# Rotating query tokens on GpSimd, and two sets of PSUM banks for the prologue's maxima, in a float32 attention kernel

**Trace summary.** One profiled execution on the slowest core, in us unless ns is written; L12 is line 12 of the kernel. 1 busy time (PEld: TensorE's weight loads), 2 busy tenths in 40 slices (PEclk: granted clock), 3 DMA queues, 4 the chain that ended last, 5 costly groups with the idle time before them and its releaser, 6 DMA issues.

```text
span 3248.9 us, 43718 instructions
## 1 busy us (share of the span) xinstructions
PE 3053.8 (94%) x17193; PEld 2920.4 (90%) x17193; DVE 1478.2 (45%) x1856; ACT 1009.9 (31%) x1447; POOL 852.4 (26%) x509
## 2 busy tenths in 40 slices
PE   7999998999999999887999999999889999999999
PEld 7999998999999999886777787777789999999999
DVE  1654545555445555744566565665433222222222
ACT  2211213111111112222766677766422111111111
POOL 0121111221121211120544456545311112121211
PEclk6999998999999999886999999999989999999999
DMA  5222220222112221120000000000211111111112
GB/s 196 67 78 93 75 90 33 78 85 72 64 65 89 79 71 58 59 73 6 8 7 2 7 5 7 8 6 1 88 35 33 46 39 40 44 45 39 39 45 78
DMA packets 45532, 166.60 MB, mean 51 GB/s; under 512 B 5792, under 2 KB 7456, under 8 KB 45216
## 3 DMA queue, kind: packets, MB, share of 16 engines
q1 hardware_dynamic: 44912, 160.89, 14.2%
q10 hardware_dynamic: 560, 4.87, 0.4%
HBM read 156.15 MB, written 9.58 MB: 51 GB/s over the span
## 4 chain that ended last, share of the span: by engine, by line
PE 49%; issue 33%; POOL 12%; DVE 3%; ACT 2%; POOLq 0%; DVEq 0%; ACTq 0%
PE ps L845 48%; POOL p_lo L475 10%; POOL w_lo L459 2%; DVE tmp L1353 1%; DVE hid_lo L1358 1%; ACT hid_hi L594 1%; ACT tmp L591 1%; DVE x L1324 0%; DVE ps L1241 0%; PE ps L941 0%; ACT tmp L539 0%; PE ps L935 0%; DVE tmp L1265 0%; ACT p L767 0%; POOLq L474 0%
## 5 line engine op out<-in xcount | busy, mean ns | idle before, releaser
L459 POOL TENSOR_TENSOR w_lo<-w_raw,w_hi 128x1024 fp32r<-128x1024 f32 (+2 forms) x190 | 462.5, 2434 | 1978.0 <-ACT w_hi L532 1978.0
L845 PE MATMUL ps<-h_hi,w_hi 128*128 128x384 f32 x2640 | 607.4, 338 | 49.7 <-DVE h_lo L1305 24.8
L845 PE MATMUL ps<-h_lo,w_hi 128*128 128x384 f32 x2640 | 604.3, 336 | 0.0
L845 PE MATMUL ps<-h_hi,w_lo 128*128 128x384 f32 x2640 | 603.5, 336 | 0.0
L845 PEld LDWEIGHTS ps<-h_hi,w_hi 128*128 128x128 f32 x2640 | 474.4, 190 | 54.1 <-issue 43.7
L532 ACT ACTIVATE w_hi<-w_raw 128x1024 fp32r<-128x1024 f32 (+2 forms) x190 | 194.6, 1025 | 984.3 <-PE ps L845 912.1
L475 POOL TENSOR_TENSOR p_lo<-p,p_hi 128x512 fp32r<-128x512 f32 (+1 forms) x304 | 381.7, 1270 | 375.9 <-ACT p_hi L769 372.5
L845 PEld LDWEIGHTS ps<-h_lo,w_hi 128*128 128x128 f32 x2640 | 475.2, 190 | 0.0
L845 PEld LDWEIGHTS ps<-h_hi,w_lo 128*128 128x128 f32 x2640 | 474.5, 189 | 0.0
L1324 DVE SCALAR_TENSOR_TENSOR x<-ps,mod,x 128x256 f32<-128x256 f32 (+5 forms) x432 | 240.1, 612 | 480.2 <-PE ps L845 478.6
L845 PE MATMUL ps<-hid_hi,w_hi 128*128 128x384 f32 x1536 | 350.4, 335 | 9.7 <-DVE hid_lo L1358 9.6
(11 more groups left out here) (135 smaller groups left out, 3567.1 us busy)
## 6 DMA issues: line engine op xcount, KB each, us to landing
w_raw<-in_wall_dram SPq DMA_DIRECT2D x174, 512.0 KB, 3.7
mod_raw<-in_mod_rows_dram SPq DMA_DIRECT2D x80, 512.0 KB, 3.5
mod_first<-in_mod_cols_dram SPq DMA_DIRECT2D x16, 512.0 KB, 15.0
x<-in_x_t_dram SPq DMA_DIRECT2D x8, 576.0 KB, 7.4
x_spill<-x ACTq DMA_DIRECT2D x1, 4608.0 KB, 15.3
x<-x_spill SPq DMA_DIRECT2D x1, 4608.0 KB, 13.5
out_dram<-x SPq DMA_DIRECT2D x8, 576.0 KB, 2.8
w_raw<-in_wall_dram SPq DMA_DIRECT2D x8, 416.0 KB, 3.1
```

The lines of the kernel that those rows point to most:

```text
L459: pool.tensor_tensor(w_lo[s][:, 0:words], w_raw[s][:, 0:words], w_hi[s][:, 0:words].bitcast(F32), ALU.subtract).then_inc(w_lo_done, 1)
L845: ins = pe.matmul(out, lhs[a], rhs[b](cols), start=first and n == 0, stop=last and n == 2)
```

**Starting point.**

- time, median of 3 runs (lowest to highest): 3251.74 us (3251.46 to 3254.78)
- the profiled execution's time, its span: 3250.7 us, 3248.9 us
- mean granted TensorE clock: 0.959
- busy: TensorE, VectorE, ScalarE, GpSimd: 94%, 45%, 31%, 26%
- prologue of the attention with its maxima: about 1462 to 1513 us of the span
- one pair in the steady state: 99.1 us, TensorE busy 91.2 us of it
- row maxima (VectorE, 144 in all): 178.1 us busy, 155.5 us idle before them

**Task.**

```python
def rope_tail(x, row, col):
    return jnp.concatenate([x[..., :QK_NOPE], axial_rope(x[..., QK_NOPE:], row, col)], axis=-1)

def mla_latent(h, ctx_ckv, ctx_kpe, P, j):
    row, col = grid_positions(h.shape[1])
    q = rope_tail(mla_queries(h, ...), row, col)     # normalised queries, rotated tail
    ckv, kpe = mla_latent_kv(h, P['mla_w_dkv'][j], P['mla_kv_norm_g'][j])
    k, v = mla_expand(ckv, kpe, P['mla_w_ukv'][j], P['mla_kn_g'][j])   # rmsnorm over 96 elements
    k = rope_tail(k, row, col)
    kc, vc = mla_expand(ctx_ckv, ctx_kpe, P['mla_w_ukv'][j], P['mla_kn_g'][j])
    o = block_attention(q, jnp.concatenate([k, kc], axis=1), jnp.concatenate([v, vc], axis=1))
    return o @ P['mla_w_o'][j]
```

**Modification.** The rotation of the query tails (four operations for each of two heads) is taken from VectorE, where it stood after the sums of the first two key units, and given to GpSimd, which starts it when ScalarE has squared the fifth query unit: in the prologue ahead of its next weight block, in a pair after the third `p_lo`. A new semaphore holds the scaling of the queries back until the rotation is done. In the prologue the maxima tiles use two sets of banks in turn, 0 to 2 and 5 to 7, and a tile waits for the reduction of the tile before the last.

```diff
+QUERY_UNITS = 5
...
         @block.gpsimd
...
+            def rotate():
+
+                pool.wait_ge(unit_sq, A.count("sq", -QUERY_UNITS))
+                for h in range(2):
+                    qr = q_tok[:, :, h, NOPE:QK]
+                    pool.tensor_tensor(rot_a[:, :, :], qr, rot_cos[:, :, :], ALU.mult)
+                    for s in range(2):
+                        ins = pool.tensor_tensor(halves(rot_b[:, :, :])[:, :, :, s, :], halves(qr)[:, :, :, 1 - s, :],
+                                                 halves(rot_sin[:, :, :])[:, :, :, s, :], ALU.mult)
+                    ins.then_inc(pool_self, 1)
+                    pool.wait_ge(pool_self, A.count("n", -1))
+                    ins = pool.tensor_tensor(qr, rot_a[:, :, :], rot_b[:, :, :], ALU.add)
+                    if h == 0:
+                        ins.then_inc(pool_self, 1)
+                        pool.wait_ge(pool_self, A.count("n", -2))
+                    else:
+                        ins.then_inc(rotated, 1)
+                    A.at["n"] += 2 - h
+                A.at["sq"] += U_QK
...
+                rotate()
                 split_lo(block_words(B_ATT))
                 with pool.Fori(0, PAIRS - 1) as p:
                     L.enter(p, b=2)
-                    A.enter(p, j=2 * STEPS)
+                    A.enter(p, j=2 * STEPS, sq=U_QK, n=3)
                     for head in range(2):
                         for j in range(STEPS):
                             p_low(head, j)
+                            if head == 0 and j == LAG - 1:
+                                rotate()
                             if j == SPLIT_AT:
                                 split_lo(block_words(B_ATT + 1) if head == 0 else WSLOT)
...
-                def max_tile(s, t):
+                def max_tile(s, t, first=0, back=0):
 
                     if t == 0:
                         pe.wait_ge(unit_free, A.count("u"))
                     if A.i is not None or A.at["m"] > 0:
-                        pe.wait_ge(max_free, A.count("m"))
+                        pe.wait_ge(max_free, A.count("m", back))
...
-                        ins = pe.matmul(ps[:, b0:b0 + n], qT_hi[s][0:QK, t * P:(t + 1) * P],
+                        ins = pe.matmul(ps[:, first + b0:first + b0 + n], qT_hi[s][0:QK, t * P:(t + 1) * P],
                                         kT_hi[s][0:QK, c0:c0 + n], start=True, stop=True)
...
                 for t in range(NT):
-                    max_tile(0, t)
+                    max_tile(0, t, t % 2 * 5 * BANK, min(t, 1))
                 max_unit(U_QK + U_TURN)
...
                 def k_units(k):
                     for i, (a, z) in enumerate(groups(KTILES, 4)):
                         unit_sums(k + i, 2 * NT + 2 * a, 2 * (z - a), NOPE)
-                        if i < 2:
-                            rotate(i)
...
-                def rotate(h):
-
-                    qr = q_tok[:, :, h, NOPE:QK]
-                    dve.tensor_tensor(rot_a[:, :, :], qr, rot_cos[:, :, :], ALU.mult)
-                    for s in range(2):
-                        ins = dve.tensor_tensor(halves(rot_b[:, :, :])[:, :, :, s, :], halves(qr)[:, :, :, 1 - s, :],
-                                                halves(rot_sin[:, :, :])[:, :, :, s, :], ALU.mult)
-                    own(ins)
-                    own(dve.tensor_tensor(qr, rot_a[:, :, :], rot_b[:, :, :], ALU.add))
...
                     elif part < 3:
+                        if part == 1:
+                            A.at["rot"] += 1
+                            dve.wait_ge(rotated, A.count("rot"))
                         scale_queries(part - 1)
...
-                def max_out(t):
+                def max_out(t, first=0):
                     n = NP if t == NT - 1 else NS + P
                     dve.wait_ge(max_mm, A.count("m", -1))
-                    dve.tensor_reduce(row_max[:, t:t + 1], ps[:, 0:n], AX_X, ALU.max).then_inc(max_free, 1)
+                    dve.tensor_reduce(row_max[:, t:t + 1], ps[:, first:first + n], AX_X, ALU.max).then_inc(max_free, 1)
...
                 for t in range(NT):
-                    max_out(t)
+                    max_out(t, t % 2 * 5 * BANK)
                 max_rows(U_QK + U_TURN, 0)
```

More of the change, by code:

```diff
@@ L324, in build @@
         unit_sq = sem("unit_sq")
+        pool_self = sem("pool_self")
+        rotated = sem("rotated")
         unit_free = sem("unit_free")
@@ L448, in _ @@
             L = Place(b=0)
-            A = Place(j=0)
+            A = Place(j=0, sq=0, n=0)
             pool.memset(ones[:, 0:P // 2], 1.0).then_inc(ones_set, 1)
@@ L1489, in _ @@
                 dve.wait_ge(turn_out, C["turn"])
-                def halves(ap):
-                    return ap.rearrange("p t (a s d) -> p t a s d", a=2, s=2)
                 def gains(g, tiles):
@@ L1530, in unit_low @@
                     unit_out(dve.tensor_tensor(out, in_, hi.bitcast(F32), ALU.subtract))
-                A.at["hi"] = A.at["sq"] = 0
+                A.at["hi"] = A.at["sq"] = A.at["rot"] = 0
                 def v_units(k):
@@ L1705, in _ @@
                 with dve.Fori(1, PAIRS - 1) as p:
-                    A.enter(p - 1, u=U_PAIR, g=6, m=2 * NT, r=1, hi=U_V + 2 * U_TURN, sq=U_QK)
-                    S.enter(p - 1, n=5 + 4 + 1)
+                    A.enter(p - 1, u=U_PAIR, g=6, m=2 * NT, r=1, hi=U_V + 2 * U_TURN, sq=U_QK, rot=1)
+                    S.enter(p - 1, n=5 + 1)
                     pair(False, False, p - 1)
@@ L1724, in groups, with halves @@
     return [(a, min(a + size, n)) for a in range(0, n, size)]
+def halves(ap):
+    return ap.rearrange("p t (a s d) -> p t a s d", a=2, s=2)
 def v_cols(t, a, z):
```

**Predicted.** The prediction took TensorE to set the pace in the attention stage, with the gain where TensorE itself waits. 11 + 1 + 19.6 = 31.6 us less gave 3220 us, range 3203 to 3238.

**After the run.** Run time went down by 1.2%.

| | before | after |
|---|---|---|
| time, median (lowest to highest) | 3252.31 us (3251.46 to 3254.78) | 3214.65 us (3210.45 to 3217.79) |
| span of the profiled execution | 3248.9 us | 3210.8 us |
| mean granted TensorE clock | 0.959 | 0.967 |
| busy: VectorE, GpSimd | 1478.2, 852.4 us | 1459.4, 893.8 us |

The ratio is 0.9882, with a 95% interval of 0.9865 to 0.9899: faster by 37.7 us, or 1.2%.

The account below looks back on a forecast made before the run.

Parts of the forecast that it names:

- The prologue's maxima: Prologue: with two sets of banks, eight large maxima tiles go from 2.78 us to about 1.4 us each, about 11 us.
- The prologue's own rotations: Prologue: the rotations stand ahead of the last sums; taking them off VectorE is worth about 1 us.
- The wait in a pair: Seven pairs, before the first maxima tile: sums come 1.95 us earlier, taken as 1.5 us because GpSimd slows some VectorE operations.
- GpSimd needs 5 to 6 us: Pairs: GpSimd's eight rotation operations, by 0.74 us for 256 columns, need some 5 to 6 us, when it is otherwise idle.
- The strongest way to the other side: Pairs: GpSimd several times slower on eight-element runs, delaying probabilities and VectorE, 3 us a pair beyond gains, 3260 us; slower 0.03.
- Without the long wait the clock does not fall: Pairs, right after the first maxima tile's wait: granted clock no longer falls to 0.55 and 0.80, about 1.3 us more each.
- the sum: Whole kernel: 11 us for prologue maxima, 1 for prologue rotations, 7 x 2.8 = 19.6 for the pairs; 31.6 us in all.
- the less likely case: First pair, TensorE at 0.50 of its clock: denser prologue matmuls may lift it earlier, up to some 13 us more.

**Why the prediction was right, and where a step of it was not.**

The prediction was 3220 us, in a range of 3203 to 3238; the kernel took 3214.65 us instead of 3252.31, 37.7 us less, where a sum of 31.6 us had been made.

**The main cause** is one wait of TensorE, once in each pair that prepares a following one, and what its clock does behind it. VectorE's rotations stood between the squares of the last key units and their sums, and the first maxima tile of the pair had to wait 2.5 us for the last sum (1.70 in the first pair). With the rotations on GpSimd it waits 0.54 us, and the granted clock, which before fell from 1.00 to 0.50 behind that wait in all seven pairs, holds. A steady pair takes 95.87 us instead of 99.47 (mean of the third to the seventh). With the rotation alone moved the kernel took 3225.18 us, a ratio of 0.9923 (0.9906 to 0.9939). With the rotation moved and work of the same shapes, on data that nobody reads, put back in its place on VectorE, the wait (2.70 us) and the falls came back and the kernel took 3247.94 us, 0.9991 (0.9982 to 1.0001) of the time before, although it kept the faster prologue; that it came so near is in part chance, as each pair now spent 6.8 us at 0.50, where most had spent 3.4 before.

Step by step:

- *The prologue's maxima come down from 2.78 us a tile to the pace of the reduction, about 1.4 us, worth 11 us.* Right: two tiles now take 2.78 us, and the row of nine takes 11.63 us instead of 22.14, 10.5 us less. With this part alone the kernel took 3242.68 us, a ratio of 0.9973 (0.9961 to 0.9984).
- *The prologue's own rotations are worth about 1 us.* Right: the stretch from the last query sums to the inverse roots took 8.50 us instead of 9.67, 1.17 less.
- *The wait in a pair gets shorter by 1.95 us, of which contention with GpSimd takes some back, so 1.5 us.* Right in kind, a little small: the wait fell from 2.50 to 0.55 us, the full 1.95 (in the first pair, where it had been 1.70, by 1.2). Beside GpSimd, one VectorE multiply grew from 0.43 to 0.64 us, but by the last sums VectorE had caught up and waited for ScalarE. The Trainium skill, "SBUF — State Buffer", section "SBUF: two separate sides", says that a VectorE operation with two SBUF inputs and a GpSimd operation that reads SBUF exclude each other from one pair of ports. That multiply is of that kind, and the trace agrees in that it got longer, by 0.2 us a pair.
- *GpSimd needs 5 to 6 us and has nothing else to do.* Right: 5.4 us, then 4.84 us idle until ScalarE delivers the next probabilities. The strongest way to the other side, GpSimd many times slower on short runs, did not come: two operations of 144 elements in runs of eight took 0.93 us together.
- *Without the long wait the clock does not fall, worth about 1.3 us a pair.* Right, and again a little small. With unread work put back on VectorE at only one of the two places the wait was 1.72 us, and two pairs with that same wait took 97.08 us without a fall and 98.52 us with one: 1.44 us for the fall. Other pairs of that kernel, with the same wait within 0.02 us, put a fall at 0.8 to 1.5 us. Wait and fall together are 1.95 + 1.44 = 3.4 us, against 2.8 us in the sum; the mean gain of the third to the seventh pair, 3.6 us, is a little more because the seventh had spent twice as long at 0.50 before.
- *The clock of the first pair may rise earlier because the prologue's matmuls are denser; held for the less likely case, so not in the sum.* This step missed. The clock did come back earlier: 18.2 us behind the first scores instead of 26.5, and the stretch of the first pair up to its first key sum took 35.11 us instead of 38.42. The first pair gave back 5.7 us, where the sum had 2.8. But the denser matmuls were not what did it. With the rotation moved, the clock came back after 18.1 us without the second set of banks and after 18.2 with it, and the first pair took 103.35 and 103.37 us. With the second set alone the clock did come back 3 us earlier than before (23.4 us), but it then fell for twice as long behind the wait (6.8 us instead of 3.4), and the pair took 108.70 us against 109.11. In all four kernels in which VectorE rotates, or does unread work in that place, in the prologue too, the first pair took 108.6 to 109.1 us. What the two kernels with short first pairs share is that VectorE has nothing there, and that there the clock was at 1.00 for a moment just ahead of the maxima (1486 to 1488 us), where it was at 0.50 before. Why that brings the clock back some 8 us earlier stays open.

Of the 38.1 us between the two profiled spans, 10.5 come from the row of maxima, 1.7 from the rest of the prologue, 5.7 from the first pair, 1.7 from the second and 18.0 from the third to the seventh; the last 0.5 lie ahead of what the change touches and are not its own. Against the sum, the first pair gave 2.9 us more, the third to the seventh 4.0 more, and the second 1.1 less: it had one fall at another place, early in the pair, behind a wait of 1.57 us that every pair has and behind which the clock had held in the kernel before.

**What to carry to other kernels.**

Look for work that stands in an engine's queue between a producer's last result and the one small instruction that releases the bottleneck engine, and move it to an engine that is idle just then; its length counts, not the busy share of either engine. Read the granted clock behind each wait of the bottleneck engine: where it falls, the wait is worth more than its length (here 1.95 us of wait were worth 3.4 us), and behind another wait of 1.63 us in the same pairs it never fell. Where two engines take turns on one buffer and each needs about as long as the other, a second buffer halves the stage: 2.78 us a tile became 1.39.

**What the runs showed of the hardware that was not expected.**

- Waits of 1.6 to 2.7 us of a busy TensorE can be enough for its clock to fall, but the length of the wait alone does not decide. Behind the wait of the first maxima tile the granted clock fell in all of the 14 pairs with 1.70 to 2.50 us in the kernel before and in the one with only the second set of banks, in the seven with 1.77 to 2.73 us where unread work was put back on VectorE at two places, in six of the seven with 1.63 to 1.74 us where it was put back at one, and in none of the 14 with 0.52 to 0.55 us in the two kernels with the rotation moved and nothing put back. Two other waits stand in every pair. In the second to the seventh pair of all six kernels, 36 pairs, the clock never fell behind the one ahead of the transposes of the keys (1.63 us), and it fell in nine behind the one ahead of the expansion of the queries (1.57 us). What sets them apart no run here shows. The Trainium skill, "TensorE: Matmul & The Clock Gate", section "What's actually happening", puts it that the throttled state is the default and that activity releases it. The falls behind waits agree with it; the 18.9 us of work at 0.50 in the last point below do not, and there the measurement decides.
- The falls in the pairs come in steps: each lost 1.7 us of clock (3.4 us at 0.50) or twice that. Kernels that differ only ahead of the pairs have them in different pairs, so a difference of some us between two kernels can be the clock's and not the change's: with only the second set of banks the second to the seventh pair together took 3.2 us longer than before, and three of them lost 3.4 us of clock, where one had.
- The clock can stay at 0.50 while TensorE is busy without a gap: in the first pair of the kernel before, 18.9 us of back-to-back matmuls from the first scores on (1513.60 to 1532.52) did not raise it, and it was at 1.00 only from 1540 us on.

The two other waits of the first point, in the changed kernel, each with the stretch behind it, the second where the clock fell:

```profile
1769.74 1.46 PE L1106 MATMUL ps<-ident,k_tok 128*96 128x128 f32 x10 [1.63 <-DVE qT_lo L1552]
```

```profile
1769.00:1775.00 6.00, 5.26 (x28) 4.33 (x29) 4.45 (x7) 4.70 (x9) 2.74 (x2) 1.00 0.00 0
```

```profile
1616.22 0.36 PE L871 MATMUL ps<-w_hi,ql_hi 128*128 128x192 f32 x1 [1.57 <-DVE qT_lo L1552]
```

```profile
1616.00:1624.00 8.00, 7.78 (x55) 7.75 (x56) 2.79 (x6) 3.06 (x7) 0.30 (x1) 0.79 0.00 0
```
